# The first blocks of h before the weights' splits, and the first three projections' products sorted by kind

## The diff under test

ScalarE makes block 0 of h and its upper part first, and then splits the weights of xa, gc and v in one go. VectorE does `accumulate(1)` and the lower part of block 0 ahead of the lower part of xa's weights. On TensorE, block 0 takes each output in turn: two upper products, the two with the lower part of h, the two with the lower weights. Each later block takes the upper products of all three outputs, then the sums of the next block's modulation, then all products with lower weights, then all with the lower part of h. The number of products is the same.

```diff
--- before.py
+++ after.py
@@ -1091,15 +1091,14 @@
                     place_rows(b - 3)
             for b in X_ON_ACT[2:]:
                 place_rows(b)
-            split_hi(LOADS[0])
 
             for b in range(SB - 4, SB):
                 j = J["x", b]
                 act.wait_ge(evacuated[j.slot], j.done)
             for k in range(KB):
                 if k == 1:
-                    split_hi(LOADS[1])
-                    split_hi(LOADS[2])
+                    for unit in LOADS[0:3]:
+                        split_hi(unit)
                 act.wait_ge(modv0_ready, k + 1)
                 nc.scalar.activation(hx(k), xT[:, k, :], ACT.Identity, scale=gsc[:, 0, k:k + 1],
                                      bias=modv[:, 0, k:k + 1]).then_inc(hx_ready, 1)
@@ -1703,9 +1702,9 @@
             dve.wait_ge(evacuated[j.slot], j.done)
             place_rows(SB - 1)
             shift_scale(0)
-            split_lo(LOADS[0])
             accumulate(1)
             low_h(0)
+            split_lo(LOADS[0])
             shift_scale(1)
             split_lo(LOADS[1])
             split_lo(LOADS[2])
@@ -2629,16 +2628,49 @@
                 ins.then_inc(psum_full, 1)
 
             mod_sums(0)
-            for k in range(KB):
+            first_three = ((("xa", 0), 0, ("x", 6)), (("gc", 0), 1, ("x", 7)), (("v", 0), 2, ("x", 5)))
+
+            def upper_product(name, k, half):
+                nc.tensor.matmul(area(name, HALVES[half]), weights(name, k)[0], h_half(k, half, 0), start=k == 0,
+                                 stop=False)
+
+            def lower_weights(name, k, half):
+                return nc.tensor.matmul(area(name, HALVES[half]), weights(name, k)[1], h_half(k, half, 0), start=False,
+                                        stop=False)
+
+            def lower_block(name, k, half):
+                return nc.tensor.matmul(area(name, HALVES[half]), weights(name, k)[0], h_half(k, half, 1), start=False,
+                                        stop=k == KB - 1)
+
+            mod_sums(1)
+            pe.wait_ge(hhi_ready, 1)
+            for name, slot, last in first_three:
+                pe.wait_ge(evacuated[slot], J[last].done)
+                pe.wait_ge(hi_done, HI[name])
+                for half in range(2):
+                    upper_product(name, 0, half)
+                pe.wait_ge(h_ready, 1)
+                for half in range(2):
+                    lower_block(name, 0, half)
+                pe.wait_ge(lo_done, HI[name])
+                for half in range(2):
+                    lower_weights(name, 0, half)
+            for k in range(1, KB):
+                pe.wait_ge(hhi_ready, k + 1)
+                for name, _, _ in first_three:
+                    for half in range(2):
+                        upper_product(name, k, half)
                 if k < KB - 1:
                     mod_sums(k + 1)
+                for name, _, _ in first_three:
+                    for half in range(2):
+                        lower_weights(name, k, half)
                 pe.wait_ge(h_ready, k + 1)
-                for name, slot, last in ((("xa", 0), 0, ("x", 6)), (("gc", 0), 1, ("x", 7)), (("v", 0), 2, ("x", 5))):
-                    if k == 0:
-                        pe.wait_ge(evacuated[slot], J[last].done)
-                        pe.wait_ge(lo_done, HI[name])
+                for name, _, _ in first_three:
                     for half in range(2):
-                        block_of(name, k, half, last=(k, half) == (KB - 1, 1))
+                        ins = lower_block(name, k, half)
+                    if k == KB - 1:
+                        ins.then_inc(psum_full, 1)
 
 
             def gate_product(name, i):
```

## The computation

```python
mod = silu(c) @ mod_w[layer] + mod_b[layer]
shift, scale, gate = jnp.split(mod, 3, axis=-1)
h = rmsnorm(x, norm_g[layer]) * (1.0 + scale) + shift
proj = h @ w_in                                   # 1024 x 6144 in layer 0
xa, ga, gb_post, gc_pre, v, gb = jnp.split(proj, EVEN_SPLITS, axis=-1)
ya = rg_lru(causal_dwconv(xa, conv_w, conv_b), ...)
yb = gb_post * causal_dwconv(gc_pre * v, sc_conv_w)
y = concatenate([ya * silu(ga), yb * silu(gb)]) @ w_out
x = x + gate * y
```

## Where the time went without the edit

| | before |
|---|---|
| median of the runs | 1291.53 us |
| profiled execution: its own time / its span | 1290.96 us / 1289.1 us |
| TensorE products, busy | 1267.9 us (98%) |
| VectorE, busy | 982.3 us (76%) |
| ScalarE, busy | 641.5 us (50%) |
| upper parts of weights, 128x1024 (L977) | 82 times, mean 1056 ns |
| lower parts of weights, 128x1024 (L1546) | 82 times, mean 1235 ns |
| chain that ended last | TensorE 89%, VectorE 7%, issue 2% |

### Profiler output for the unedited kernel

How to read it: one execution, slowest core, us unless ns; L and a number is a source line. 1 busy time by engine, 2 the same in 40 slices (tenths; PEclk the granted TensorE clock), 3 DMA queues, 4 the chain that set the end, 5 groups by cost and what they waited for, 6 DMA issues and landing times.

```text
span 1289.1 us, 15493 instructions
## 1 busy us (share of the span) xinstructions
PE 1267.9 (98%) x5655; PEld 1047.0 (81%) x5655; DVE 982.3 (76%) x1148; ACT 641.5 (50%) x904; POOL 318.7 (25%) x187
## 2 busy tenths in 40 slices
PE   6999999999999999999999999999999999999997
PEld 6877888888888888888888888888888888888886
DVE  6899996878878886868467599849748747797677
ACT  7456656465646464635558465234233334443353
POOL 1033443443524333000000013133232121423200
PEclk8999999999999999999999999999999999999999
DMA  9712333323232331597848302232222232782053
GB/s 303 210 49 70 92 109 95 102 73 114 70 115 70 114 117 63 184 381 270 296 155 272 112 17 66 73 93 64 74 90 67 68 96 81 283 288 65 18 178 132
DMA packets 151507, 167.31 MB, mean 130 GB/s; under 512 B 6342, under 2 KB 125318, under 8 KB 151432
## 3 DMA queue, kind: packets, MB, share of 16 engines
q1 hardware_dynamic: 151432, 166.33, 40.3%
HBM read 141.14 MB, written 25.17 MB: 129 GB/s over the span
## 4 chain that ended last, share of the span: by engine, by line
PE 89%; DVE 7%; issue 2%; SPq 1%; ACT 1%; DMA 0%; DVEq 0%; ACTq 0%
PE psum L2400 29%; PE psum L2402 29%; PE psum L2401 29%; DVE whole_x L2003 1%; DVE w_lo L1546 1%; DVE X L1636 1%; SPq L631 1%; PE psum L2547 1%; DMA raw<-in_hy_w_in 0%; ACT w_hi L977 0%; SPq L620 0%; DVE bufs L1785 0%; DVE w_lo L1568 0%; DVE late L1629 0%; PE psum L2553 0%
## 5 line engine op out<-in xcount | busy, mean ns | idle before, releaser
L2400 PE MATMUL psum<-X,w_hi 128*128 128x512 f32 x1252 | 490.6, 392 | 1.4 <-DVE X L1683 0.8
L2402 PE MATMUL psum<-X,w_lo 128*128 128x512 f32 x1252 | 488.6, 390 | 0.0
L2401 PE MATMUL psum<-X,w_hi 128*128 128x512 f32 x1252 | 488.6, 390 | 0.0
L2400 PEld LDWEIGHTS psum<-X,w_hi 128*128 128x128 f32 x1252 | 235.8, 188 | 52.6 <-issue 1.7
L2402 PEld LDWEIGHTS psum<-X,w_lo 128*128 128x128 f32 x1252 | 235.7, 188 | 49.1
L2401 PEld LDWEIGHTS psum<-X,w_hi 128*128 128x128 f32 x1252 | 235.8, 188 | 48.5 <-issue 0.2
L999 ACT ACTIVATE w_hi<-ssum 128x512 fp32r<-128x512 f32 x156 | 97.1, 626 | 142.9 <-PE psum L2402 106.3
L1546 DVE TENSOR_TENSOR w_lo<-raw,w_hi 128x1024 fp32r<-128x1024 f32 x82 | 101.2, 1235 | 79.7 <-ACT w_hi L977 79.4
L1568 DVE TENSOR_TENSOR w_lo<-ssum,w_hi 128x512 fp32r<-128x512 f32 x156 | 131.2, 849 | 25.8 <-ACT w_hi L999 25.2
L928 POOL TENSOR_TENSOR ssum<-raw 128x512 f32<-128x512 f32 x39 | 72.9, 1869 | 313.5 <-DMA raw<-in_pool_w_in 253.8
L936 POOL TENSOR_TENSOR ssum<-ssum,raw 128x512 f32<-128x512 f32 x39 | 61.2, 1570 | 340.3 <-DVE w_lo L1568 340.3
(11 more groups left out here) (277 smaller groups left out, 1993.3 us busy)
## 6 DMA issues: line engine op xcount, KB each, us to landing
raw<-in_hy_w_in SPq DMA_DIRECT2D x48, 512.0 KB, 5.1
raw<-in_hy_w_out SPq DMA_DIRECT2D x48, 512.0 KB, 4.9
raw<-in_pool_w_in SPq DMA_DIRECT2D x32, 512.0 KB, 5.0
aux<-in_mod_w SPq DMA_DIRECT2D x16, 512.0 KB, 4.1
y_dram<-bufs SPq DMA_DIRECT2D x16, 512.0 KB, 2.7
raw<-in_mod_w SPq DMA_DIRECT2D x16, 512.0 KB, 6.1
y_dram<-gb_ SPq DMA_DIRECT2D x16, 512.0 KB, 3.2
raw<-in_pool_w_out SPq DMA_DIRECT2D x16, 512.0 KB, 5.5
```

The source lines that it names most:

```text
L2400: nc.tensor.matmul(out_, whi, xhi, start=first, stop=False, skip_group_check=check)
L2401: nc.tensor.matmul(out_, whi, xlo, start=False, stop=False, skip_group_check=check)
L2402: return nc.tensor.matmul(out_, wlo, xhi, start=False, stop=last, skip_group_check=check)
```

## Forecast, written ahead of the run

The prediction took TensorE to bound this stretch and summed 1.3 us (loop) + 1.2 (last block) - 1.4 (ahead of ga) = 1.1 us gained. It expected 1290.5 us, 8 in 10 between 1289.2 and 1291.8.

## Measured

The kernel needs nearly the same time, 0.15% more.

The changed kernel took 1293.62 us (median of 19 runs), the kernel before 1291.14 us beside it (19 runs). The ratio is 1.0015 with a 95% interval of 1.0008 to 1.0022: 1.9 us slower (1.0 to 2.8; the two medians lie 2.5 us apart), where 1.1 us faster was forecast. The profiled execution took 1293.62 us.

What follows compares the result with a forecast made beforehand.

Steps and rivals of the forecast that it cites:

- The first product 2.65 us earlier: At the kernel's start: block 0 before the weight splits lets the first dense product start at about 25.5 us, not 28.17.
- 1.3 us of it left for the loop, at an unchanged pace: In the block loop: sums behind six upper products cost 1.35 of the 2.65 us, so the chain gains only 1.3 us.
- strongest counter-case: Staged modulation weights land late, each block waits some 0.5 us, plus 1.4 us before ga: near 1294.3 us; slower given 0.05.
- About 5 us a block before and after: In the loop: the chain from sums to scale to block sets a pace of about 5 us a block, in both orders.
- The last block: At the last block: its upper products no longer wait for the 1.23 us of its lower part, 1.2 us gained.
- The loss ahead of ga: Before ga: its weights are split only once xa is complete, with four products left behind it; TensorE waits about 1.4 us.

## Review

### Why the prediction was wrong

The main cause of the measured 1.9 us of loss is the place of the sums in TensorE's new order: the small sums that prepare the next block stand behind six upper products instead of ahead of them, and each block takes 5.26 us instead of 5.06. With the sums put ahead again from block 2 on, and nothing else changed, the kernel took 0.9999 of the time of before (0.9988 to 1.0010) instead of 1.0015, some 2 us less. The gain that should have outweighed such costs did not come either, because the earlier start ran into a wait for modulation weights that had not landed; without this wait the kernel took 1.0002 (0.9994 to 1.0011). With three things taken away at once (the wait for these weights, the sums behind the upper products, the last block by kind and not output by output) it took 0.9991 (0.9982 to 0.9999), some 3 us less than the changed kernel.

The times of this table are read from one profile each, those of the last column from all runs; "stretch" is from the end of the sums of block 2 (the third of the eight blocks of h) to the first product of ga, the projection after the first three. With TensorE's new order the stretch holds 120 wide products, with the old one 126, which is 1.4 us more: a stretch as long as that of before is still a loss. The last column is an estimate of the time at full clock, to which the end of this section comes.

| kernel | first product | sums of block 2 end | ga starts | stretch | ratio to before | at full clock (before beside it) |
|---|---|---|---|---|---|---|
| before | 28.17 | 35.91 | 70.62 | 34.71 | 1 | 1280.0 to 1280.6 |
| changed | 26.01 | 36.08 | 73.63 | 37.55 | 1.0015 | 1282.2 (not on record) |
| changed, no wait for the weights | 26.52 | 35.66 | 71.82 | 36.16 | 1.0002 | 1282.2 (1280.0) |
| changed, last block by output | 25.71 | 34.87 | 70.83 | 35.96 | 1.0008 | 1281.9 (1280.0) |
| changed, eight products more | 28.58 | 38.91 | 75.12 | 36.21 | 1.0021 | 1283.0 (1280.0) |
| changed, sums ahead | 28.63 | 37.18 | 71.76 | 34.58 | 0.9999 | 1280.2 (1280.4) |
| changed, all three | 28.53 | 37.28 | 71.14 | 33.86 | 0.9991 | 1279.6 (1280.6) |
| TensorE's new order alone | 28.02 | 37.40 | 73.61 | 36.21 | 0.9999 | 1282.7 (1280.4) |
| the other engines' new orders alone | 28.08 | 35.97 | 72.98 | 37.01 | 1.0004 | 1280.8 (1280.0) |

Point by point, as the profiles of before and after show it:

- **The first product 2.65 us earlier: right in kind.** It came 2.16 us earlier (26.01 against 28.17 us), with the clock at 0.50 there, as the prediction said. In other profiles with the same new orders it came at 25.7 to 28.6 us, so that the gain is not there in each execution.
- **1.3 us of it left for the loop, at an unchanged pace: the step that failed.** The prediction charged the six upper products ahead of the sums once, with 1.35 us, and let 1.3 us of the earlier start pass on to the loop. That failed twice, first at the sums of block 2 and then in the pace (two points below). The sum asked when TensorE reaches the sums of block 2, not when their inputs are there. VectorE's seven additions for them take 3.4 us, and they start when the staged weights land: at 31.94 us in the changed kernel, after 2.41 us of waiting, and between 30.7 and 31.9 us in each run that waited for them. Before, VectorE came to them at 30.66 us and did not wait; how much earlier they had landed is not shown. The sums ended at 36.08 us, 0.17 later than before, instead of 1.3 earlier. Where the weights landed at 30.73 us (last block by output) the sums ended at 34.87, 1.04 earlier than before; where they were not waited for, at 35.66, since there the clock stood at 0.50 until 32 us. The weights were issued behind three loads of 0.5 MB on the same queue and landed 6.77 us after their issue, while the queue moved 290 GB/s. The Trainium skill, page "DMA: Bandwidth & Descriptors", section "Queues, rings and completion order", says that each DMA engine takes its descriptors in the order of the ring. The trace agrees in that the weights land after the loads ahead of them; no run here issued them earlier. The prediction did name late weights as its strongest counter-case, at 0.5 us a block and 1294.3 us, but the wait came once, at block 2, and not at every block; that its time lies near the measured 1293.62 is luck.
- **The clock, not in the sum.** TensorE stood for 1.83 us at this wait, and right behind it its granted clock was 0.50 for some 3 us; the sums and products up to the next block lost about 1.3 us. With the wait gone the clock stayed up, and the stretch was 36.16 instead of 37.55 us. Wait and clock together are about 1.7 us by the ratios. The Trainium skill, page "TensorE: Matmul & The Clock Gate", section "HAM oscillation — how this bites in real kernels", says that waits for transfers between stretches of products can send the clock down again; those of its example, about 3 to 5 us, are longer than the waits here. Two profiles here show a fall behind a wait (1.83 us in the changed kernel, 1.28 and 0.53 us in the one with TensorE's old order). But the 1.68 us of waiting ahead of ga brought no fall, and the kernel with eight more products meant for this wait (1.0021 of the time of before) had no wait to fill in its profile, so that idle time as the trigger is not shown.
- **"About 5 us a block before and after": 0.2 us off, five times, and the main cause.** Before, 18 products stood between a block's sums and its first product, now 12. In the changed kernel these 12 take from 47.81 to 50.77 us, and scale, block and upper part take until 50.72: the slack is used up, and each block takes 5.26 us instead of 5.06, though no idle time over 0.3 us shows and TensorE counts as busy throughout. With the sums put ahead of the upper products again a block took 5.04 us, after one shorter round of 4.46.
- **The last block.** Its upper products no longer wait for its lower part: from the last sums to its first product it took 3.82 us instead of 5.07, as forecast (1.2 us). The loss ahead of ga was forecast at 1.4 us and is 1.8: from the last block's first product to ga 6.07 instead of 4.24 us, of which 1.68 are waiting. With the last block output by output the wait was 0.71 us.

In the prediction's own terms, it added up 1.3 us at the sums of block 2, nothing for the pace, 1.2 ahead of the last block and -1.4 ahead of ga, 1.1 us gained. The profile has -0.17, -2.3 (about 1.0 of pace, 1.3 of clock), 1.25 and -1.83: 3.0 us lost at ga, 1.9 by the ratio.

How the 1.9 us divide is not settled by the ratios: undone one at a time, each piece brings the ratio down to between 0.9999 and 1.0008, with intervals of 0.001 either way, and TensorE's new order alone lost 1.5 us on the stretch in its profile (36.21 against 34.71) and nothing in its ratio (0.9999, 0.9987 to 1.0011). The granted clock tells more. Each run's span and mean granted clock are on record, and their product is an estimate of the time that the run would take at full clock (a microsecond at the lower level counts as half a one, also where TensorE only waits). The means, good to some 0.7 us, part the kernels by the place of the sums: 1281.9 to 1283.0 us in the five that have them behind the upper products, 1279.6 to 1280.8 in all others. TensorE's new order alone took 2.3 us more than the kernel before beside it; its ratio hides that, since its runs had a mean clock of 0.9932 and those of the kernel before 0.9916. The kernel without the wait for the weights took as long as the changed one, so that its shorter time goes with its higher clock (0.9936 against 0.9927). Only the profiled execution shows what the wait itself costs.

What stays open is why the clock differs between these kernels, and why the weights land at 30.7 us in one profile and at 31.9 in the next.

### What to carry to other kernels

An earlier start of the busiest engine is worth only what the next input of the loop allows: ask, before the sum, when the data for the second and third round land, and which engine prepares them. When work is sorted anew, count what stands between a value's maker and its user; here six products moved from one side of two small sums to the other took the slack out of every round, without an idle line in the trace that would have told. Where differences of 0.1 to 0.2% are at stake, compare the granted clock of the runs as well as their times. And when buffers are reused, finishing all outputs together at the end delays the first one that has to make room.

### What the runs showed of the hardware that was not expected

TensorE's clock fell at the start of the kernel too, while it was busy with transposes and small sums, at a time that differs between profiles: in the changed kernel it was 1.00 until 22 us, in the run with all three costs undone 0.50 from 20 us on with TensorE busy throughout, as the busy time by stretch of that run shows:

```profile
20.00:22.00 2.00, 2.00 (x12) 2.00 (x10) 0.69 (x1) 0.00 (x0) 1.08 (x2) 0.50 1.20 290
```

It rose again only a few microseconds into the dense products (at about 29 us in the changed kernel, 33 us in that run). This moved the first product by up to 2.9 us between kernels with the same order of work (25.71 to 28.63 us), more than the change as a whole cost.

The clock also fell once more in mid-kernel, between 620 and 635 us, while TensorE was busy for nearly all of 600 to 640 us, and not in every execution. The busy time by stretch of the kernel without the wait for the weights, then of TensorE's new order alone:

```profile
600.00:640.00 40.00, 39.54 (x193) 32.61 (x192) 24.20 (x33) 22.52 (x33) 0.00 (x0) 1.00 0.93 328
```
```profile
600.00:640.00 40.00, 39.39 (x178) 32.56 (x177) 23.24 (x31) 19.95 (x31) 0.00 (x0) 0.91 0.90 316
```

What comes behind the start of ga is the same in all nine kernels, and its length follows the mean clock of these 40 us: 1216.6 us where it was 1.00 (one profile), 1218.2 to 1218.8 at 0.96 (four), 1219.9 to 1220.1 at 0.91 (four). So up to 3.5 us of difference between two executions arise 550 us behind the place of the change.
